# Attention: the last two diagonal key tiles of a unit in one score bank and one exponential

**Profiler page.** The page is one execution under the profiler, slowest core; times in us unless marked ns, Lnnn a source line. Parts: engine busy times, 40 slices in busy tenths (PEclk is TensorE's granted clock), DMA queues, the critical chain, the costliest instruction groups (busy, mean ns, idle before and its releaser), DMA issues.

```text
span 728.4 us, 11345 instructions; the slowest of 8 cores (724.4 to 728.4 us)
## 1 busy us (share of the span) xinstructions
PE 644.4 (88%) x3150; PEld 287.8 (40%) x3210; DVE 428.0 (59%) x672; ACT 378.5 (52%) x658; POOL 236.3 (32%) x245
## 2 busy tenths in 40 slices
PE   3898979959979978999999999879999999999990
PEld 1343324424434444444443344324444444444440
DVE  4755778723453578888888888602222222226997
ACT  0566774664533368878878788873222222222332
POOL 4663324544440114211111111113344444442433
PEclk9999999969998989999999999999999999999996
DMA  8973044302221000010000000000655544503533
GB/s 242 304 239 102 14 103 118 101 7 74 66 83 34 29 3 0 3 59 1 2 1 1 2 1 1 1 1 1 202 173 174 165 128 138 141 7 107 183 145 144
DMA packets 26636, 60.14 MB, mean 83 GB/s; under 512 B 3152, under 2 KB 14928, under 8 KB 26448
## 3 DMA queue, kind: packets, MB, share of 16 engines
q1 hardware_dynamic: 26144, 58.96, 26.7%
q10 hardware_dynamic: 432, 0.45, 0.3%
HBM read 48.85 MB, written 8.39 MB: 79 GB/s over the span
## 4 chain that ended last, share of the span: by engine, by line
PE 66%; DVE 11%; issue 10%; ACT 8%; DMA 3%; POOL 1%; DVEq 0%; SPq 0%; ACTq 0%; POOLq 0%
PE ps L645 28%; PE ps L879 9%; PE ps L844 6%; PE ps L892 6%; PE ps L918 4%; PE ps L914 4%; ACT tmp L1058 3%; PE ps L930 2%; DMA wst<-xTc 2%; PE ps L660 2%; DVE xTb L1323 2%; DVE xTb L1308 2%; ACT ZA L1024 2%; DVE ZA L1220 1%; DVE mx L1270 1%
## 5 line engine op out<-in xcount | busy, mean ns | idle before, releaser
L645 PE MATMUL ps<-xTb,wbf 128*128 128x512 bf16 x874 | 208.4, 388 | 14.2 <-ACT tmp L1012 4.5
L1058 ACT ACTIVATE tmp<-ps 128x512 bf16<-128x512 f32 (+1 forms) x320 | 159.0, 531 | 41.9 <-PE ps L879 19.1
L645 PEld LDWEIGHTS ps<-xTb,wbf 128*128 128x128 bf16 x896 | 87.1, 99 | 118.8 <-issue 21.6
L879 PE MATMUL ps<-qT,kT 97*128 97x512 bf16 (+1 forms) x320 | 109.9, 349 | 21.9 <-ACT tmp L1058 17.0
L1270 DVE TENSOR_REDUCE mx<-ps 128x2 f32<-128x1024 f32 x96 | 113.6, 1215 | 5.2 <-PE ps L844 3.4
L892 PE MATMUL ps<-tmp,Vp 128*128 128x512 bf16 (+3 forms) x299 | 96.4, 346 | 0.3
L1294 DVE SCALAR_TENSOR_TENSOR Vp<-Vp,ps 128x512 f32<-128x512 f32 x32 | 22.0, 688 | 126.6 <-PE ps L918 126.6
L844 PE MATMUL ps<-kT,qT 96*128 96x512 bf16 (+2 forms) x320 | 89.9, 350 | 2.8 <-DVE mx L1270 1.9
L598 POOL TENSOR_TENSOR tmp<-tmp,ZA 128x512 f32<-128x512 f32 x16 | 20.2, 1265 | 193.3 <-ACT tmp L1067 190.5
L1274 DVE TENSOR_REDUCE mx<-ps 128x1 f32<-128x128 f32 (+3 forms) x128 | 56.7, 484 | 37.8 <-PE ps L847 37.2
L879 PEld LDWEIGHTS ps<-qT,kT 97*128 97x128 bf16 x320 | 30.9, 97 | 96.7 <-issue 84.6
(11 more groups left out here) (142 smaller groups left out, 849.8 us busy)
## 6 DMA issues: line engine op xcount, KB each, us to landing
wst<-w_g SPq DMA_DIRECT2D x36, 512.0 KB, 4.1
out<-xTb SPq DMA_DIRECT2D x15, 512.0 KB, 2.7
wst<-w_o SPq DMA_DIRECT2D x8, 512.0 KB, 6.9
qT<-x SPq DMA_DIRECT2D x8, 512.0 KB, 6.7
wst<-xTc SPq DMA_DIRECT2D x7, 512.0 KB, 8.9
qT<-xTc SPq DMA_DIRECT2D x6, 512.0 KB, 10.3
wst<-w_v SPq DMA_DIRECT2D x4, 512.0 KB, 6.9
qT<-nmT SPq DMA_DIRECT2D x128, 0.2 KB
```

The costliest lines, as they stand in the source:

```text
L645: i = e.matmul(dst, lhsT=lhsT[:, dk, :], rhs=xTb[:, dk, ts(tc)], start=dk == 0, stop=dk == 7)
L879: i = e.matmul(ps[:, slot % 2, c0:512], lhsT=kT[0:97, h, j * 128:(j + 1) * 128], rhs=qT[0:97, h, c * 512 + c0:(c + 1) * 512], start=True, ...
L1058: e.activation(out=PT[slot % NP][:, c0:512], in_=ps[:, slot % 2, c0:512], func=AF.Exp, scale=QSCALE).then_inc(a_exp, 1)
```

**Starting point.**

| | before |
|---|---|
| time, median of 3 runs | 731.0 us |
| time of the profiled execution | 730.13 us |
| its span on the slowest core | 728.4 us |
| TensorE matmul (PE) busy | 644.4 us, 88% |
| VectorE (DVE) busy | 428.0 us, 59% |
| ScalarE (ACT) busy | 378.5 us, 52% |
| score matmuls (L879) | 320, 109.9 us |
| exponentials (L1058) | 320, 159.0 us |

**Task.**

```python
def mla_attention(c_q, c_kv, k_pe, cos, sin, g_q, w_uq, g_kv, w_ukv):
    ...
    for start in range(0, seq, Q_BLOCK):
        end = start + Q_BLOCK
        s = jnp.einsum('bqhd,bkhd->bhqk', q[:, start:end], k[:, :end]).astype(jnp.float32) * scale
        causal = jnp.arange(end)[None, :] <= (start + jnp.arange(Q_BLOCK))[:, None]
        p = jax.nn.softmax(jnp.where(causal, s, -jnp.inf), axis=-1)
        outs.append(jnp.einsum('bhqk,bkhd->bqhd', p.astype(v.dtype), v[:, :end]))
    o = jnp.concatenate(outs, axis=1)
    return o.reshape(o.shape[0], seq, MLA_WIDTH)

h = jnp.einsum('bsd,dn->bsn', x, w_in[l]) + b_in[l]
y_a = mla_attention(...) * jax.nn.silu(z_a)
y_b = spatial_gating(u, v, ...) * jax.nn.silu(z_b)
merged = sigmoid(g_a) * (y_a @ w_oa) + sigmoid(g_b) * (y_b @ w_ob)
x = layer_norm(DN_ALPHA * x + merged @ w_out, ln_g, ln_b)
```

**Change tried.** The tiles of 256 and 128 queries of each unit become one slot: their scores and masks go to columns 0 to 255 and 256 to 383 of one bank, one exponential covers the 384 columns, and two V products read from it. A unit then has 4c + 3 slots. The plan's model of slots, columns and times is adapted, so the order of scores, V products and sweeps is computed anew.

```diff
-    slots = [(u, j) for u, (c, h) in enumerate(UNITS) for j in range(4 * c + 4)]
+    slots = [(u, j) for u, (c, h) in enumerate(UNITS) for j in range(4 * c + 3)]
...
-        return 512 - max(0, j - 4 * UNITS[u][0]) * 128
+        return 512 if j <= 4 * UNITS[u][0] else 384
...
-            pe += columns(slot) + (144 if j >= 4 * UNITS[u][0] else 0)
+            pe += columns(slot) + max(0, 144 * (j + 1 - 4 * UNITS[u][0]) - (144 if j == 4 * UNITS[u][0] + 1 else 0)
+                                      - (144 if j == 4 * UNITS[u][0] + 2 else 0))
...
-            if j == 4 * UNITS[u][0] + 3:
+            if j == 4 * UNITS[u][0] + 2:
...
+        def tiles(c, j):
+
+            if j < 4 * c + 2:
+                return [(j, 0, max(0, j - 4 * c) * 128)]
+            return [(j, 0, 256), (j + 1, 256, 384)]
...
-                    c0 = max(0, j - 4 * c) * 128
                     w.wait_ge(d_row[u % NU], 64 * (u // NU + 1))
                     w.wait_ge(a_exp, slot - 1)
-                    i = e.matmul(ps[:, slot % 2, c0:512], lhsT=kT[0:97, h, j * 128:(j + 1) * 128],
-                             rhs=qT[0:97, h, c * 512 + c0:(c + 1) * 512], start=True, stop=j < 4 * c)
-                    if j >= 4 * c:
-                        i = e.matmul(ps[:, slot % 2, c0:c0 + 128], lhsT=identb[:, :], rhs=maskK[:, :], start=False, stop=True)
+                    for j, at, c0 in tiles(c, j):
+                        to = at + 512 - c0
+                        i = e.matmul(ps[:, slot % 2, at:to], lhsT=kT[0:97, h, j * 128:(j + 1) * 128],
+                                     rhs=qT[0:97, h, c * 512 + c0:(c + 1) * 512], start=True, stop=j < 4 * c)
+                        if j >= 4 * c:
+                            i = e.matmul(ps[:, slot % 2, at:at + 128], lhsT=identb[:, :], rhs=maskK[:, :], start=False, stop=True)
                     i.then_inc(p_s, 1)
...
-                    e.matmul(ps[:, 2 + u % 2, c0:512], lhsT=V4[:, j, v0:v0 + 128], rhs=PT[slot % NP][:, c0:512], start=j == 0,
-                             stop=j == 4 * c + 3).then_inc(p_pv, 1)
+                    for j, at, c0 in tiles(c, j):
+                        i = e.matmul(ps[:, 2 + u % 2, c0:512], lhsT=V4[:, j, v0:v0 + 128], rhs=PT[slot % NP][:, at:at + 512 - c0],
+                                     start=j == 0, stop=j == 4 * c + 3)
+                    i.then_inc(p_pv, 1)
...
-                    e.activation(out=PT[slot % NP][:, c0:512], in_=ps[:, slot % 2, c0:512], func=AF.Exp,
-                                 scale=QSCALE).then_inc(a_exp, 1)
+                    n = sum(512 - c0 for j, at, c0 in tiles(c, j))
+                    e.activation(out=PT[slot % NP][:, 0:n], in_=ps[:, slot % 2, 0:n], func=AF.Exp, scale=QSCALE).then_inc(a_exp, 1)
```

**Effect.** Run time went down by 0.52%.

The kernel with the change takes 726.03 us (median of 14 runs, 724.34 to 729.35) against 730.79 us before. The ratio is 0.9948, 95% interval 0.993 to 0.9966: 3.8 us faster, between 2.5 and 5.1. It is worked out from fast executions alone and so is not the quotient of the two medians, of which the one before holds two slow executions of 766.92 and 812.04 us. The profiled execution took 726.92 us, with a span of 725.2 us on the slowest core.

The account below looks back on a forecast made before the run. The matrix engine was taken as busiest of three nearly loaded engines, held back by scores waiting for a bank. From 731.0 us, 2.2 us of ScalarE time and about 0.3 us at the stage's end gave 728.5 us, range 724.5 to 732.0.

Parts of the forecast that it names:

- faster by over 0.5%: Whole kernel: outcome given chance 0.32, beside 0.56 for within 0.5% and 0.12 for slower by over 0.5%.
- ScalarE's saved time: Last diagonal tiles: one 384-column exponential replaces two, saving 171 ns in 32 units, 5.5 us; 40%, 2.2 us, returned.
- 32 hand-overs: Attention stage, one per unit: said to be saved along with 5.5 us of ScalarE, with no time of their own.
- The end of the stage: End of attention, no maxima left: ScalarE sets the pace, 27.68 us busy from 460 to 500 us; about 0.3 us more.
- Only those microseconds can come back: Attention stage: recoverable time is scores waiting for the exponential that frees a score bank, 17.0 us in 45 waits.
- The slower case: Merged bank released after two score and two mask matmuls: ScalarE starves 0.1 to 0.2 us more per unit, about 733.5 us.

**Why the prediction was right in time and wrong in cause.**

- **The time.** 728.5 us was forecast, with 724.5 to 732.0 us as the range; 726.03 us was measured. Direction and range held; the gain was 3.8 us by the ratio where 2.5 was forecast. That is 0.52%, just inside the outcome "faster by over 0.5%", which had been given 0.32. That the size comes near is luck: the term that made up most of the forecast brought next to nothing, and one that had no price brought the gain.
- **The main cause: one turn fewer of the two score banks in each unit.** With the last two diagonal tiles in one bank, but read by two exponentials as before and in the old order of steps, the kernel took 726.18 us, ratio 0.9939 to the kernel before (0.9919 to 0.9958). Before, the scores of the 128-query tile had to wait for the bank that the exponential two tiles earlier was still reading, and the next unit's first scores for the bank after that. In the 24 units with c = 1 to 3 these two waits cost the matrix engine 2.0 and 1.1 us; with the shared bank 0.1 and 0.1 us. That is 2.9 of the 4.1 us by which the attention stage became shorter on the two cores compared; the rest came mostly ahead of the other diagonal tiles of these units (7.5 to 6.3 us). Own banks with the same places in the order took 737.29 us, so it is not the places; a sixth buffer for the exponentials shortened the stage by at most 0.7 us of 4.7, and by the ends of the matmuls ScalarE never stood idle for a buffer in the kernel before, so it is not the buffers to any extent that shows.
- **The step that failed: ScalarE's saved time.** The sum said that merging saves 171 ns of ScalarE in each of 32 units, 5.5 us, of which 40%, 2.2 us, come back. That term is next to nothing in the kernel before: with 167 ns cut from the 256-column exponential of 30 units, and nothing else changed, it took 730.38 us, ratio 0.9998 (0.9984 to 1.0012), and its attention stage 235.6 us against 236.1. From 280 to 520 us the idle time ahead of the next exponential rose from 4.6 to 8.3 us, nearly all of the 4.0 us saved there. The prediction saw that idle time and named it, and still returned 40%. The Trainium skill, Perfetto Trace Analysis, section Optimizing Scalar/DVE Operations, says that grouping operations can improve throughput if the engine is saturated. This case lies outside that condition: ScalarE worked 31.98 of 40 us, and its shorter work gained nothing that shows.
- **The hand-overs.** The prediction counted "32 hand-overs" and gave them no price. The turn of the banks that each of them spares is the main cause above: with it alone, the attention stage went from 236.1 to 231.4 us (medians of the cores), with the whole change to 231.5 us.
- **The end of the stage.** The sum added 0.3 us there, where ScalarE was said to set the pace. No run shows this term by itself. The row it was read from has ScalarE busy for 27.68 us and the matrix engine for 33.66 us, and the shorter exponential, which covered the end too, gained nothing that shows.
- **The bound that misled.** "Only those microseconds can come back" took the 17.0 us that the waits view gives for scores behind exponentials. That wait is 16.1 us after, while the stage became 4.5 us shorter; on a core of the kernel before whose trace holds all V products it was 15.6 us, so it did not fall at all. Counted from start to start, the matrix engine lost 39.7 us ahead of scores before and 33.1 us after. The waits view sees a stall only after the modelled end of the matmul ahead, 378 ns for 512 columns, though the next could have started after 0.22 us. The Trainium skill, Perfetto Trace Analysis, section Identifying the Most-Contended Engine, holds that the busy share of pipelined matmuls is no good measure of the headroom; the trace agrees, with 37.06 of 40 us busy in mid-stage on one core and 39.7 us lost ahead of scores in a stage of 236.2 us on another.
- **The danger.** The slower case had ScalarE starve 0.1 to 0.2 us more per unit, because the merged bank is released only after four matmuls. That came: in the 24 units with c = 1 to 3 ScalarE stands idle 211 ns on average ahead of the merged exponential, where it was 100 ns ahead of the 256-column one. But the 191 ns ahead of the 128-column one went with it.
- **The recomputed order.** It is worth nothing that shows: the old order with the same merging took 726.5 us, ratio 0.9961 (0.9944 to 0.9978), with a stage of 231.5 us in both. It moved losses about: with the merging in both, the new order took those ahead of full tiles from 22.8 to 17.0 us, those ahead of sweeps from 5.4 to 7.5 us, and those ahead of the first two diagonal tiles (c = 1 to 3) from 4.0 to 7.2 us.
- **What stays open.** In the new order, two exponentials on the shared bank took 727.95 us, ratio 0.9976 (0.9963 to 0.9988), against 0.9948 (0.993 to 0.9966) with one; in the old order 0.9939 with two and 0.9961 with one. The stages go the same way: in the new order 232.4 us with two exponentials and 231.5 us with one, in the old order 231.4 and 231.5 us (medians of the cores). Whether the single exponential adds anything to the shared bank can't be told: the signs differ and the intervals overlap. Nor did a run separate the bank from what comes with it: the pair has one signal in place of two, and its two exponentials, both ready at once, follow each other without a stop. That these are no cause of their own is argued, not tested: one signal at the end of the pair releases nobody sooner than two, and time taken off ScalarE gained nothing that shows while the banks were separate.

**What to carry to other kernels.**

Where two engines pass tiles through a ring of two buffers, a short tile can cost a whole turn of the ring, as here, so where the partner's wait for that turn shows, pack short tiles into one buffer and count turns before instructions. Before pricing a shorter instruction, look at what its engine waits for right behind it: if that is the partner's next tile, the saving is waited for. Price stalls of the matrix engine by the distance of matmul starts, as here the list of waits left out what lay within the tail of the matmul ahead.

**What was not expected of the hardware.**

Exponentials that follow each other directly overlap. The 256- and 128-column ones have rows of 383 and 277 ns, 660 together, but on the shared bank the pair took 0.55 us in the timeline:

```profile
393.90 0.55 ACT L1084 ACTIVATE tmp<-ps 128x256 bf16<-128x256 f32 x2 [0.36 <-PE ps L906]
```

Two of 512 columns (594 ns each) take 1.08 us. So one exponential of 384 columns (489 ns) in place of such a pair saves some 60 ns, not the 171 ns of the rows: even had ScalarE been the limit, 32 units would have given about 2 us.
